# Two transformer blocks on one core: later half of x behind two weight quarters, first pieces by k tile, and a reordered attention loop in block 2

**Profile.** How to read it: one execution, slowest core, us unless ns; L and a number is a source line. 1 busy time by engine, 2 the same in 40 slices (tenths; PEclk the granted TensorE clock), 3 DMA queues, 4 the chain that set the end, 5 groups by cost and what they waited for, 6 DMA issues and landing times.

```text
span 1620.1 us, 18657 instructions
## 1 busy us (share of the span) xinstructions
PE 1581.8 (98%) x7684; PEld 1312.0 (81%) x7684; DVE 1059.0 (65%) x1321; ACT 773.4 (48%) x887; POOL 29.1 (2%) x24
## 2 busy tenths in 40 slices
PE   8999999999999999899998999999999998999997
PEld 6888888888888888788886888888888886788886
DVE  5778565666875657955556876567955556875655
ACT  5645444456554445654344354445554444354443
POOL 0100000001000000000100000000000010000000
PEclk9999999999999999999999999999999999999999
DMA  8535555454355554444633454554543633365551
GB/s 306 180 107 198 189 197 186 156 192 146 132 206 184 195 189 161 180 156 133 167 130 113 168 188 182 185 195 166 204 150 134 149 130 130 132 219 182 184 195 63
DMA packets 54243, 273.78 MB, mean 169 GB/s; under 512 B 18704, under 2 KB 19344, under 8 KB 22160
## 3 DMA queue, kind: packets, MB, share of 16 engines
q1 hardware_dynamic: 40496, 268.05, 46.3%
q10 hardware_dynamic: 13664, 4.55, 2.0%
HBM read 271.53 MB, written 1.05 MB: 168 GB/s over the span
## 4 chain that ended last, share of the span: by engine, by line
PE 81%; DVE 11%; ACT 5%; issue 2%; DMA 0%; ACTq 0%; DVEq 0%; PEldq 0%
PE psum L391 24%; PE psum L393 24%; PE psum L392 24%; DVE wl L1211 5%; PE psum L431 3%; ACT wh L863 3%; PE psum L764 1%; PE psum L485 1%; DVE arena L1335 1%; PE psum L738 1%; ACT arena L1112 1%; PE psum L770 1%; DVE work L1300 1%; DVE arena L1293 1%; DVE work L1671 1%
## 5 line engine op out<-in xcount | busy, mean ns | idle before, releaser
L1211 DVE TENSOR_TENSOR wl<-raw,wh 128x2048 fp32r<-128x2048 f32 x250 | 573.6, 2298 | 424.8 <-ACT wh L863 421.6
L391 PE MATMUL psum<-wh,xh 128*128 128x512 f32 (+1 forms) x1632 | 648.4, 397 | 4.9 <-DVE work L1671 1.8
L393 PE MATMUL psum<-wh,xl 128*128 128x512 f32 (+1 forms) x1632 | 634.3, 389 | 0.0
L392 PE MATMUL psum<-wl,xh 128*128 128x512 f32 (+1 forms) x1632 | 633.3, 388 | 0.0
L863 ACT ACTIVATE wh<-raw 128x2048 fp32r<-128x2048 f32 x250 | 476.1, 1910 | 321.7 <-PE psum L393 315.2
L391 PEld LDWEIGHTS psum<-wh,xh 128*128 128x128 f32 x1632 | 308.0, 189 | 77.2 <-issue 19.3
L393 PEld LDWEIGHTS psum<-wh,xl 128*128 128x128 f32 x1632 | 307.6, 189 | 63.4
L392 PEld LDWEIGHTS psum<-wl,xh 128*128 128x128 f32 x1632 | 308.2, 189 | 58.0
L391 PE MATMUL psum<-wh,ah 128*128 128x512 f32 (+1 forms) x360 | 141.7, 394 | 6.4 <-DVE work L1671 6.4
L393 PE MATMUL psum<-wh,al 128*128 128x512 f32 (+1 forms) x360 | 140.9, 391 | 0.0
L392 PE MATMUL psum<-wl,ah 128*128 128x512 f32 (+1 forms) x360 | 140.8, 391 | 0.0
(11 more groups left out here) (156 smaller groups left out, 1075.2 us busy)
## 6 DMA issues: line engine op xcount, KB each, us to landing
raw<-in_weights SPq DMA_DIRECT2D x250, 1024.0 KB, 4.8
arena<-in_rpb ACTq DMA_DIRECT2D x32, 96.0 KB, 6.6
raw<-in_weights SPq DMA_DIRECT2D x8, 256.0 KB, 7.5
out<-arena SPq DMA_DIRECT2D x3, 256.0 KB, 3.0
x<-in_x SPq DMA_DIRECT2D x2, 256.0 KB, 3.5
x<-in_x ACTq DMA_DIRECT2D x2, 256.0 KB, 7.0
arena<-in_table_decay SPq DMA_DIRECT2D x1, 512.0 KB, 5.1
work<-in_masks SPq DMA_DIRECT2D x1, 512.0 KB, 5.2
```

Source lines behind the costliest of these rows:

```text
L391: nc.tensor.matmul(dst, lh, right(wh, slot), start=start, stop=False)
L392: nc.tensor.matmul(dst, lh, right(wl, slot), start=False, stop=False)
L393: return nc.tensor.matmul(dst, ll, right(wh, slot), start=False, stop=stop)
L1211: nc.vector.tensor_tensor(wl[:, slot, :], raw[:, slot, :], wh[:, slot, :].bitcast(F32), ALU.subtract).then_inc(split_ready.sem, 1)
```

**Starting point.**

| what | value |
|---|---|
| time, median of 3 runs | 1621.87 us (1618.8 to 1624.56) |
| the profiled execution's own time | 1621.89 us |
| its span | 1620.1 us |
| TensorE matmuls busy | 1581.8 us (98%), x7684 |
| VectorE busy | 1059.0 us (65%) |
| ScalarE busy | 773.4 us (48%) |
| GpSimd busy | 29.1 us (2%) |
| mean granted TensorE clock | 0.994 |
| granted clock, 830 to 885 us | 0.94 |
| granted clock, 1195 to 1255, 1320 to 1380, 1380 to 1425 us | 0.97, 0.97, 0.96 |
| GpSimd, one addition of 128x768 | 2211 ns |

**Reference program.**

```python
def second_block(x, w_in, g_mix, ...):
    for l in range(DEPTH):
        h = rms_norm_2(x, g_mix[l])
        proj = h @ w_in[l]
        c_q, c_kv, k_r, qkv_b, qkv_c, gate_logits = jnp.split(proj, IN_SPLITS_2, axis=-1)
        y_a = mla_mixer(c_q, c_kv, k_r, g_q[l], g_kv[l], w_uq[l], w_ukv[l])
        ...
        y_b = dilated_mixer(q_b, k_b, qkv_b[:, :, 2])
        ...
        y_c = neighbourhood_mixer(qkv_c[:, :, 0], qkv_c[:, :, 1], qkv_c[:, :, 2], rpb[l])
        gates = jax.nn.sigmoid(gate_logits.astype(jnp.float32)).astype(x.dtype).reshape(B, S, N_BRANCH, D_MODEL)
        merged = (gates[:, :, 0] * (y_a @ w_pa[l])
                  + gates[:, :, 1] * (y_b @ w_pb[l])
                  + gates[:, :, 2] * (y_c @ w_pc[l]))
        x = x + merged @ w_o[l]
        h = rms_norm_2(x, g_ffn[l])
        x = x + (jax.nn.silu(h @ w1[l]) * (h @ w3[l])) @ w2[l]
    return rms_norm_2(x, g_final)
```

**Patch.**

- Start: the second half of x is now issued on the same queue as the weights, behind the first two quarters; the first two pieces are taken k tile by k tile, with both row tiles of x inside each, and the transposes of x's second half come after the second k tile of the first piece. ScalarE and VectorE take the quarters and x's groups in alternation.
- Block 2's loop: the low half of a piece is made one step later (piece q + 2 instead of q + 3 in the step of piece q), and the high half of piece q + 3 before the exponentials of the next step instead of behind them. The transposes of `cq`, `ck`, and of the branch outputs `yb` and `ya` come after the step's attention instead of before it, and `yb`, `ya`, `ya_last` in the steps 17, 19 and 20 instead of all in 19.
- The first sum of two branches is added by GpSimd instead of VectorE.
- Eight pieces of a layer of block 2 that hold fewer than 2048 columns are loaded and split at their own width.
- The transposes of `bq` come after piece 5 instead of between the pieces 4 and 5.

```diff
--- before.py
+++ after.py
@@ -62,6 +62,9 @@
 PIECES = DEPTH * (N1 + N2)
 
 
+NARROW = {0: 4 * A_COLS, 1: 4 * A_COLS, 6: 1536, 9: 1024, 12: 1024, 13: 1024, 32: 1024, 33: 1024}
+
+
 PROJ, ACC, TR = 0, 2, 6
 
 
@@ -82,8 +85,8 @@
     "al_ready": (11, 11),
     "aq_ready": (0, 1), "ak_ready": (0, 1),
     "s_full": (0, STEPS), "max_ready": (0, STEPS), "p_ready": (0, STEPS),
-    "o_full": (0, 6), "o_free": (0, 6), "bias_in": (0, 256), "bias_ready": (0, 1), "merged_ready": (0, 2),
-    "dve_step": (52, 85), "act_step": (6, 0),
+    "o_full": (0, 6), "o_free": (0, 6), "bias_in": (0, 256), "bias_ready": (0, 1), "merged_ready": (0, 2), "sum_ready": (0, 2),
+    "dve_step": (52, 83), "act_step": (6, 0),
 }
 
 BETWEEN = {"x_ready": 4, "sumsq_ready": 1, "var_ready": 1, "root_ready": 1, "rms_ready": 1}
@@ -160,13 +163,9 @@
     order = [("norm1", 4), ("a", 2), ("bq", 2), ("bqk", 1), ("aq", 4), ("bk", 2), ("ak", 1),
              ("bk_last", 1), ("ak_rest", 3)]
     for m in range(STEPS):
-        if m == 5:
-            order.append(("cq", 2))
-        if m == 7:
-            order.append(("ck", 2))
-        if m == 19:
-            order += [("yb", 1), ("ya", 2)]
         order.append((("pt", m), 2 if 8 <= m < 16 else 1))
+        order += {5: [("cq", 2)], 7: [("ck", 2)], 17: [("yb", 1)], 19: [("ya", 1)],
+                  20: [("ya_last", 1)]}.get(m, [])
     order += [("yc", 2), ("m0", 2), ("m1", 2), ("norm2", 4)]
     at, where = 0, {}
     for stage, n in order:
@@ -289,6 +288,7 @@
         s_full, max_ready, p_ready = S["s_full"], S["max_ready"], S["p_ready"]
         o_full, o_free = S["o_full"], S["o_free"]
         bias_in, bias_ready, merged_ready = S["bias_in"], S["bias_ready"], S["merged_ready"]
+        sum_ready = S["sum_ready"]
         x_rest_loaded = ctx.enter_context(nc.semaphore("x_rest_loaded"))
         x_loaded = ctx.enter_context(nc.semaphore("x_loaded"))
         consts_loaded = ctx.enter_context(nc.semaphore("consts_loaded"))
@@ -323,6 +323,14 @@
                  (neg_tri, consts["neg_tri"]), (neg_ones, consts["neg_ones"]), (col_mask[:, :], consts["col_mask"])]
 
 
+        def width(L, q):
+            return NARROW.get(q, PIECE) if L.block == BLOCK_2 else PIECE
+
+        def layer_of(q):
+            if q < DEPTH * N1:
+                return Layer(BLOCK_1, q // N1), q % N1
+            return Layer(BLOCK_2, (q - DEPTH * N1) // N2), (q - DEPTH * N1) % N2
+
         def used(L, q):
             return piece_used.by(L, q + 1)
 
@@ -352,14 +360,19 @@
             for i in range(8):
                 sp.dma_start(quarter(raw, i), weights[i // 4][:, (i % 4) * 512:(i % 4 + 1) * 512])\
                     .then_inc(quarter_loaded[i], 16)
+                if i == 1:
+                    for t in range(NT):
+                        sp.dma_start(x[:, t, 512:1024], x_in[t * P:(t + 1) * P, 512:1024])\
+                            .then_inc(x_rest_loaded, 16)
             for s in range(2):
                 sp.sem_inc(raw_full[s].sem, 16)
             sp.dma_start(raw[:, 2, :], weights[2]).then_inc(raw_full[2].sem, 16)
 
             def next_piece(q):
 
+                n = width(*layer_of(q))
                 sp.wait_ge(split_ready.sem, q - RING + 1)
-                sp.dma_start(raw[:, q % RING, :], weights[q]).then_inc(raw_full[q % RING].sem, 16)
+                sp.dma_start(raw[:, q % RING, 0:n], weights[q][:, 0:n]).then_inc(raw_full[q % RING].sem, 16)
 
             next_piece(RING)
             next_piece(RING + 1)
@@ -397,7 +410,7 @@
                 return lambda w, slot: w[:, slot, kk * n + a:kk * n + b]
 
             def project(L, q, use, k0, n=512, nk=4, first=True, last=True, left=None, a=0, b=None,
-                        done=True, wait=True, slot=None, between=None, left_ready=None, quarters=None):
+                        done=True, wait=True, slot=None, between=None, left_ready=None):
 
 
                 left = left or (xh, xl)
@@ -409,8 +422,6 @@
                     if first:
                         pe.wait_ge(*bank_freed(L, use, t))
                     for kk in range(nk):
-                        if quarters is not None and t == 0:
-                            pe.wait_ge(quarter_split, quarters + kk + 1)
                         if left_ready is not None and t == 0 and kk % 2 == 0:
                             pe.wait_ge(*xl_ready.by(L, left_ready + kk // 2 + 1))
                         mm = split_product(proj_bank(L, use, t)[:, 0:b - a], *left, k0 + kk, t,
@@ -551,6 +562,24 @@
                 L = Layer(BLOCK_1, layer)
                 if layer == 0:
                     norm1(L, (0, 1))
+
+                def first_piece(q, k0, between=None):
+                    for kk in range(4):
+                        pe.wait_ge(quarter_split, 4 * q + kk + 1)
+                        if kk % 2 == 0:
+                            pe.wait_ge(*xl_ready.by(L, (k0 + kk) // 2 + 1))
+                        for t in range(NT):
+                            if k0 + kk == 0:
+                                pe.wait_ge(*proj_free[t].by(L, 0))
+                            mm = split_product(bank(PROJ + t), xh, xl, k0 + kk, t, columns(4, 512, kk, 0, 512),
+                                               q, k0 + kk == 0, k0 + kk == 7)
+                            if (k0 + kk, t) == (7, 0):
+                                mm.then_inc(proj_full[0].sem, 1)
+                        if between and kk == 1:
+                            between()
+                    mm.then_inc(piece_used.sem, 1)
+
+                def x_rest():
                     pe.wait_ge(x_rest_loaded, 16 * NT)
                     pe.sem_inc(x_ready.sem, 2)
                     norm1(L, (2, 3))
@@ -591,8 +620,8 @@
 
 
                 if layer == 0:
-                    project(L, 0, 0, 0, last=False, left_ready=0, wait=False, quarters=0)
-                    project(L, 1, 0, 4, first=False, left_ready=2, wait=False, quarters=4)
+                    first_piece(0, 0, x_rest)
+                    first_piece(1, 4)
                 else:
                     project(L, 0, 0, 0, last=False, left_ready=0, between=lambda: norm1(L, (2, 3)))
                     project(L, 1, 0, 4, first=False, left_ready=2)
@@ -680,9 +709,9 @@
                 project(L, 3, 1, 4, first=False)
 
                 project(L, 4, 2, 0, last=False)
+                project(L, 5, 2, 4, first=False)
                 pe.wait_ge(*rotated_ready.by(L, 2))
                 staged_t(TR2["bq"], 0)
-                project(L, 5, 2, 4, first=False)
 
                 pe.wait_ge(*xl_ready.by(L, 6))
                 project(L, 6, 3, 0, n=768, nk=2, left=(ah, al), a=0, b=384, done=False)
@@ -806,18 +835,6 @@
                         project(L, q, 19 + q - 32, 0, between=between)
                     if m == 0:
                         latent_t(TR2["ak_rest"] + 2, ak_tok, (3,))
-                    if m == 5:
-                        pe.wait_ge(*proj_free[1].by(L, 11))
-                        staged_t(TR2["cq"], 1)
-                    if m == 7:
-                        pe.wait_ge(*proj_free[1].by(L, 12))
-                        staged_t(TR2["ck"], 0)
-                    if m == 19:
-                        pe.wait_ge(*o_free.by(L, 4))
-                        transpose_k(L, TR2["yb"], lambda t, k: y[:, t, k * P:(k + 1) * P], (4, 5))
-                        for b in range(2):
-                            transpose_k(L, TR2["ya"] + b, lambda t, k: y[:, t, k * P:(k + 1) * P],
-                                        (2 * b, 2 * b + 1))
                     if m < STEPS - 1:
                         attend(m)
                         if m + 1 < 4:
@@ -827,6 +844,19 @@
                         if m + 1 == 16:
                             pe.wait_ge(*proj_free[1].by(L, 13))
                         scores(m + 1)
+                    if m == 5:
+                        pe.wait_ge(*proj_free[1].by(L, 11))
+                        staged_t(TR2["cq"], 1)
+                    if m == 7:
+                        pe.wait_ge(*proj_free[1].by(L, 12))
+                        staged_t(TR2["ck"], 0)
+                    if m == 17:
+                        pe.wait_ge(*o_free.by(L, 4))
+                        transpose_k(L, TR2["yb"], lambda t, k: y[:, t, k * P:(k + 1) * P], (4, 5))
+                    if m == 19:
+                        transpose_k(L, TR2["ya"], lambda t, k: y[:, t, k * P:(k + 1) * P], (0, 1))
+                    if m == 20:
+                        transpose_k(L, TR2["ya_last"], lambda t, k: y[:, t, k * P:(k + 1) * P], (2, 3))
                 weighted(STEPS - 1)
                 project(L, 35, 22, 0, between=branch_c_t)
 
@@ -846,8 +876,6 @@
         def _(act):
             act.dma_start(ident[:, :], consts["ident"]).then_inc(ident_loaded, 16)
             act.dma_start(gain1[:, :, :], gains1).then_inc(gain1_loaded, 16)
-            for t in range(NT):
-                act.dma_start(x[:, t, 512:1024], x_in[t * P:(t + 1) * P, 512:1024]).then_inc(x_rest_loaded, 16)
```

(97 more changed lines are left out.)

**Effect.** The kernel now needs 1.5% less time.

The changed kernel takes 1599.53 us (median of 4 runs, 1598.48 to 1599.85), the kernel before 1622.36 us (median of 4, 1618.8 to 1624.56). The medians are 22.8 us apart. The ratio is 0.9851, 95% interval 0.9838 to 0.9864, which is 22 to 26 us. 15 us were forecast.

What follows compares the result with a forecast made beforehand. TensorE was taken to bound the kernel, busy 1581.8 of 1620.1 us. The terms 1.5 + 7.5 + 4 + 2.5 + 1.5 - 2 = 15 us gave 1607 us from 1622, with 1599 to 1616 eight times in ten.

Steps and rivals of the forecast that it cites:

- The mechanism that the prediction gave for the attention loop: Block 2's loop: VectorE idles 2.96 us for a high half, delaying the merge; low halves one step later find high halves ready.
- the low clock: TensorE's clock falls after a late merge (0.94 from 830 to 885 us); 4 us won over two layers.
- the smaller waits: TensorE's smaller waits on transposes and sums: 1.5 us won.
- the start of the program: First product needs only x's first group and one quarter, so can start near 10.1 instead of 11.66 us: 1.5 us won.
- The merges: TensorE's waits for merges, 8.2 us over the whole program: 7.5 us of them won.
- New waits in the loop: 2 us set against the gain: VectorE close to the pieces' use, exponentials behind a 1.9 us split, slower sums on GpSimd.
- The first rotation: TensorE's wait for the first rotation, whose transposes now come after a whole product: 2.5 us won.
- a sum on GpSimd: Sums moved to GpSimd take about 2.9 us each there, with slack of more than one product.

**Why the gain was larger than forecast, and one step of it had the wrong sign.**

The forecast was 15 us; the medians are 22.8 us apart. The mechanism that the prediction gave for the attention loop was right. What failed were two terms of its sum that were much too small, the low clock (4 us counted, up to 8.5 found) and the smaller waits (1.5 counted, 8.0 found), and the start of the program, counted as a gain of 1.5 us, which costs 4.7 us.

**The main cause.** In block 2's attention loop VectorE made the low half of the piece three ahead. ScalarE finished the high half of that piece only in the same step, so VectorE stood 2.9 us on average in front of each of 22 low halves (64.2 us in one loop), and then 2.29 us in the subtraction, while the copy or merge that TensorE needed next was queued behind it. Making the low half of the piece two ahead, whose high half is a step old, removed that: this is the main cause of the gain. This move alone, in the kernel before, took it from 1620.27 to 1597.98 us; taken out of the changed kernel together with ScalarE's part, it gave 18.7 us back (1618.22 us against 1599.53). ScalarE's part, the high half ahead of the exponentials, is worth nothing beside it (1598.31 us with both). The Trainium skill, "Perfetto Trace Analysis", section on the per-engine timelines, says that VectorE and ScalarE execute in strict order; the trace agrees: in the kernel before, the first merge started at 872.65 us, when the low half ahead of it, itself 2.96 us late, was done. With the low half moved VectorE's idle time hardly shrank (64.2 us before low halves, then 63.0 us before copies); its place in the queue changed.

**The merges: right, also in size.** The prediction counted 7.5 of the 8.2 us of waits for merges; all 8.2 us went.

**The clock: right mechanism, mis-sized term.** It counted 4 us, from one stretch at 0.94 seen in the first layer. By the granted clock the low level cost up to 8.5 us in block 2: 3.4 us after the 3.2 us wait for the first merge in layer 0, and 1.8 and 3.3 us in layer 1. All of it went in the changed kernel's profile. That one was lucky in one place: behind the 2.06 us wait for a rotation described below, the clock read 0.86 from 672 to 684 us (1.7 us) in the four other profiles of kernels with the same code there, and 1.00 in this one. The Trainium skill, "TensorE: Matmul & The Clock Gate", section "HAM oscillation — how this bites in real kernels", describes such a pattern, waits (there for DMA) after which the array goes on at half rate; here the trace has 0.66 from 870 to 880 us behind a wait of 3.21 us, with matmuls at 0.63 us, and 1.00 when the wait is gone.

**The smaller waits: mis-sized.** The prediction counted 1.5 us for all of them. Waits of TensorE for the copies that weighted sums need (2.8 us), for exponentials (1.5 us), for evictions into the arena (1.5 us) and for branch transposes (2.0 us) were all on the list before, and so were 0.7 us for other copies: 8.5 us together, and all went. All but the branch transposes, 6.5 us, went with the low half's move alone, so they had the same source as the merges; the branch transposes' 2.0 us stayed there and went only with the other parts of the change. The waits for the sums even rose, from 1.7 to 2.2 us, so 8.0 us is the net.

**New waits in the loop: none.** 2 us were set against the gain, for low halves made just in time. TensorE's list has no wait for a low half in block 2. The low half of a piece is still made during the product before the one that reads it.

**The first rotation: too large, because the wait moved on.** 2.5 us were counted for the transposes of `bq`, which now come after a whole product. Their wait of 2.33 us went, but TensorE now waits 2.06 us for the rotation of `aq` some 13 us later, where it had not waited. All waits for rotations together fell from 4.3 to 3.4 us, 0.9 us.

**The start: the step with the wrong sign.** The prediction gave it 1.5 us because the first product could start earlier. It did, by 3.0 us (8.67 against 11.66 us), and the start still costs 4.7 us: with the old start put back the changed kernel takes 1594.88 us against 1599.53. The prediction followed TensorE only to its first product. In the first 30 us the new order took away the 2.8 us wait for the second transposes of x, and put in 2.3 us of waits for low halves and 2.9 us for the eviction of the first banks, which comes late because the row scale of x does. In the changed kernel's profile the clock then fell (0.77 from 25 to 40 us). Up to the first addition to x, TensorE was idle 8.1 us instead of 5.5 and busy 124.3 us instead of 121.5 with the same work: together the 5.4 us by which that addition is late (132.4 against 127.0 us).

A second delay lies beside it. The low halves of piece 1 end later (VectorE alternates them with x's groups), the load of piece 4 waits for them (issued at 21.72 instead of 18.01 us), the tables and piece 5 stand behind it on the same queue, ScalarE makes the high half of piece 5 3.5 us later (37.28 against 33.77 us), and behind that it evicts the bank for the product of piece 4. Where the clock had not fallen this eviction was what TensorE waited for last, 0.7 to 1.2 us in three profiles with a new start. In the changed kernel's own profile TensorE was later than the eviction and did not wait. Bringing the transposes of x one k tile forward won 2.0 us, taking piece 1 by row tile 0.6 us. How the 4.7 us divide between the two delays is not shown, since no run moves the loads alone.

**The sum.** In the profiles block 2 won 28.1 us: TensorE's idle time fell by 17.1 us (waits of 8.2 + 8.5 + 0.9 - 0.5) and its busy time by 11.0 us. Of these the low clock explains up to 8.5; the other 2.5 us or more are not assigned to a row. The start took 5.4 us back, which leaves 22.6 us in the spans. From the 15 us forecast one comes there, to 0.1 us, by adding 0.7 (merges), 4.5 (clock), 6.5 (smaller waits), 2.0 (the new waits that did not come) and the unassigned 2.5 us, and taking off 1.6 (rotation) and 6.9 (start, from +1.5 to -5.4). The errors partly cancelled: the terms of block 2 were 14.6 us too small together and hid a start with the wrong sign.

**What to carry to other kernels.**

An engine that executes in order should be given no work whose input another engine is still making while a short instruction that the bottleneck needs stands behind it: look at what its idle time is in front of, not at how much idle time it has. When one such wait is found, count every wait and every stretch of low clock that follows from the same queue, not only the longest one. A wait that is taken away can come back at the next place that needs the same queue, as the rotation's did. At a start, follow the bottleneck past its first instruction, through each bank it needs back and each load on whose signal something else is queued: a first matmul 3.0 us earlier was worth nothing here, because two later waits took its place.

**What the runs showed that was not expected.**

- The prediction put a sum on GpSimd at 2.9 us. An addition of 128x1024 there took 2.40 us or 4.38 us, in both layers the same pair. Behind the start of the longer one a low half of VectorE took 3.89 us, where 2.29 is usual. The timeline of the changed kernel, second layer:

```profile
1359.63 2.40 POOL L1834 TENSOR_TENSOR work<-work 128x1024 f32<-128x1024 f32 x1 [67.56 <-DVE work L1710]
...
1366.64 2.29 DVE L1247 TENSOR_TENSOR wl<-raw,wh 128x2048 fp32r<-128x2048 f32 x1
1366.80 4.38 POOL L1834 TENSOR_TENSOR work<-work 128x1024 f32<-128x1024 f32 x1 [4.77 <-DVE work L1710]
...
1369.44 3.89 DVE L1247 TENSOR_TENSOR wl<-raw,wh 128x2048 fp32r<-128x2048 f32 x1
```

  The Trainium skill, "GPSIMD Engine Reference", section "Key points", says that GpSimd shares its SBUF interfaces with VectorE and that they contend when a VectorE instruction has two SBUF inputs. The trace agrees: the subtraction reads `raw` and `wh`, and one addition and one subtraction are longer, by 2.0 and 1.6 us. The low half at 1366.64 us, which had started 0.16 us before the addition, kept its 2.29 us. The times fit instructions that take turns: the addition ends at 1371.18 us, 2.25 us after that first low half (1368.93), and the second low half at 1373.33 us, 2.15 us after the addition. So the move of two additions, 2.4 us of VectorE in a layer, gave it 0.8 us. TensorE waited for neither of the two instructions themselves, but the last merge and the last sum stand behind the longer low half on VectorE, and TensorE's wait for that sum was 1.1 us in each layer, where it had been 0.9.

- The same code of the start, with the same wait of 2.9 us for the eviction at its end, ran on with a granted clock of 0.77 from 25 to 40 us in the changed kernel's profile and of 1.00 in that of the changed kernel with the old split order. The first addition to x came 2.2 us later in the former. A shorter wait did the same: behind the 2.06 us wait for the rotation of `aq` the clock fell in four of five profiles. So whether one such wait lowers the clock can differ between executions.
